# GLA on one core: a tile's two chunks issued side by side, samples in pairs of 32 rows

### What does this kernel compute?

```python
def gla_chunked(q, k, v, loga, s0, chunk):
    ...
    q_d = q * jnp.exp(b)
    k_d = k * jnp.exp(-b)
    causal = jnp.tril(jnp.ones((chunk, chunk), bool))
    attn = jnp.where(causal, jnp.einsum('bnchd,bnshd->bnhcs', q_d, k_d), 0.0)
    o_intra = jnp.einsum('bnhcs,bnshv->bnchv', attn, v)
    u = jnp.einsum('bnchd,bnchv->nbhdv', k * jnp.exp(b_last - b), v)
    decay = jnp.exp(jnp.moveaxis(b_last[:, :, 0], 1, 0))[..., None]

    def step(s, xs):
        d, uc = xs
        return d * s + uc, s

    s_final, s_prev = lax.scan(step, s0.astype(f32), (decay, u))
    o_inter = jnp.einsum('bnchd,nbhdv->bnchv', q_d, s_prev)
    return (o_intra + o_inter).reshape(B, T, H, DV), s_final
```

### What does the change do?

For a tile of two chunks, the two scores-times-values products are issued next to each other (array rows and output partitions 0 to 63 for one, 64 to 127 for the other), then one wait for the state that the second chunk needs, then the two queries-times-state products next to each other, as two column tiles of 128x64. For the samples, each of the eight products writes only the 32 output rows that hold its sequence, and products for the lower and the upper 32 rows alternate.

```diff
                         out = ps[:TS, 6, 0:DV]
                         pe.matmul(out, at[:TS, e % 2, :], gvs[:, :], start=True, stop=False)
-                        for b in range(DB):
-                            last = pe.matmul(out, qdm[:, TS * b:TS * b + TS], s0[:, b, :], start=False, stop=b == DB - 1)
+                        for b in range(DB // 2):
+                            for half in range(2):
+                                b2, rows = b + 4 * half, slice(32 * half, 32 * half + 32)
+                                last = pe.matmul(ps[rows, 6, 0:DV], qdm[:, TS * b2 + 32 * half:TS * b2 + 32 * half + 32],
+                                                 s0[:, b2, :], start=False, stop=b == DB // 2 - 1)
                         last.then_inc(ga_o, 1)
...
                         for c in range(2):
                             rows = slice(CH * c, CH * c + CH)
                             pe.matmul(ps[rows, 6, 0:DV], at[rows, e % 2, :], gv[rows, i, :], start=True, stop=False)
-                            chunk = 2 * (n - 1) + c
-                            pe.wait_ge(ga_s, 26 * h + chunk + 1)
+                        pe.wait_ge(ga_s, 26 * h + 2 * n)
+                        for c in range(2):
+                            rows, chunk = slice(CH * c, CH * c + CH), 2 * (n - 1) + c
                             last = pe.matmul(ps[rows, 6, 0:DV], gq[:, at0 + CH * c:at0 + CH * c + CH],
                                              sx[:, chunk % 4, :], start=False, stop=True)
                         last.then_inc(ga_o, 1)
```

### What did one profiled run look like?

How to read it: one execution, slowest core, us unless ns; L and a number is a source line. 1 busy time by engine, 2 the same in 40 slices (tenths; PEclk the granted TensorE clock), 3 DMA queues, 4 the chain that set the end, 5 groups by cost and what they waited for, 6 DMA issues and landing times.

```text
span 3001.0 us, 42303 instructions
## 1 busy us (share of the span) xinstructions
PE 2640.4 (88%) x15731; PEld 2270.3 (76%) x15731; DVE 1360.3 (45%) x2746; ACT 689.1 (23%) x1187; POOL 678.0 (23%) x515
## 2 busy tenths in 40 slices
PE   3968999988777888889969999596899999999996
PEld 3968889987666777767745464596899898989894
DVE  5047999993566764233333243522512223131316
ACT  2034121112234443122232231301221111111111
POOL 5211212220000100100010000031443333333343
PEclk9979999999899999999977696698999999999999
DMA  5142322224211101355442341432011111111101
GB/s 191 52 111 53 95 98 88 87 67 109 62 53 38 46 27 43 114 157 173 146 156 89 103 136 48 166 133 103 29 57 43 42 42 42 42 42 42 42 28 60
DMA packets 174266, 244.03 MB, mean 81 GB/s; under 512 B 44401, under 2 KB 150034, under 8 KB 164754
## 3 DMA queue, kind: packets, MB, share of 16 engines
q1 hardware_dynamic: 140498, 204.03, 21.2%
q10 hardware_dynamic: 33600, 37.80, 3.7%
HBM read 180.00 MB, written 59.08 MB: 80 GB/s over the span
## 4 chain that ended last, share of the span: by engine, by line
PE 59%; DVE 20%; issue 7%; ACT 4%; DMA 3%; DVEq 3%; SPq 2%; POOL 2%; ACTq 0%; POOLq 0%; PEldq 0%
DVE masks L1734 6%; PE ps L1251 4%; PE ps L1252 4%; PE ps L1253 4%; PE ps L1273 4%; PE ps L1272 4%; PE ps L1271 4%; DVE maskS L1734 3%; PE ps L865 2%; PE ps L866 2%; PE ps L867 2%; PE ps L787 2%; PE ps L788 2%; PE ps L789 2%; PE ps L1205 2%
## 5 line engine op out<-in xcount | busy, mean ns | idle before, releaser
L417 POOL TENSOR_TENSOR pool_go<-pool_go 128x1 f32<-128x1 f32 x73 | 15.9, 218 | 2083.9 <-PE ps L867 938.5
L2130 DVE TENSOR_TENSOR res<-res,ps 128x512 f32<-128x512 f32 (+1 forms) x270 | 184.8, 687 | 516.5 <-PE ps L1273 516.5
L422 POOL TENSOR_TENSOR w_lo<-raw,w_hi 128x512 fp32r<-128x512 f32 x292 | 378.0, 1327 | 10.5
L865 PE MATMUL ps<-xt_hi,w_hi 128*128 128x368 f32 x768 | 261.8, 341 | 5.7 <-ACT kT L1362 5.3
L1251 PE MATMUL ps<-xt_hi,w_hi 128*128 128x368 f32 x768 | 254.1, 331 | 3.8 <-SPq L374 3.8
L866 PE MATMUL ps<-xt_lo,w_hi 128*128 128x368 f32 x768 | 256.6, 334 | 0.0
L867 PE MATMUL ps<-xt_hi,w_lo 128*128 128x368 f32 x768 | 255.8, 333 | 0.0
L1252 PE MATMUL ps<-xt_lo,w_hi 128*128 128x368 f32 x768 | 254.4, 331 | 0.0
L1253 PE MATMUL ps<-xt_hi,w_lo 128*128 128x368 f32 x768 | 253.9, 331 | 0.0
L1271 PE MATMUL ps<-w_hi,a_hi 128*128 128x512 f32 (+1 forms) x576 | 227.0, 394 | 8.5 <-DVE res L2130 8.5
L1273 PE MATMUL ps<-w_lo,a_hi 128*128 128x512 f32 (+1 forms) x576 | 227.0, 394 | 0.0
(11 more groups left out here) (296 smaller groups left out, 6106.8 us busy)
## 6 DMA issues: line engine op xcount, KB each, us to landing
raw<-w_stream SPq DMA_DIRECT2D x73, 1024.0 KB, 5.0
kpg<-cache_k SPq DMA_DIRECT2D x128, 128.0 KB, 2.1
qT_d<-kT ACTq DMA_DIRECT2D x48, 184.0 KB, 1.9
gate_d<-kT ACTq DMA_DIRECT2D x48, 184.0 KB, 1.9
gst<-gate_d SPq DMA_DIRECT2D x16, 552.0 KB, 5.2
gvog_d<-kT ACTq DMA_DIRECT2D x64, 128.0 KB, 1.9
qraw<-qT_d SPq DMA_DIRECT2D x64, 128.0 KB, 2.9
vpg<-cache_v ACTq DMA_DIRECT2D x64, 128.0 KB, 2.7
```

The costliest lines, as they stand in the source:

```text
L422: last = pool.tensor_tensor(w_lo[:, s, part], raw[:, s, part], w_hi[:, s, part].bitcast(F32), ALU.subtract)
L865: pe.matmul(out, hi, xt_hi[:, k, cols], start=k == 0, stop=False)
```

### How long did it take before?

| | before |
|---|---|
| median of 3 runs | 2991.57 us |
| profiled execution, own time | 3002.93 us |
| its span in the profile | 3001.0 us |
| PE (TensorE matmul) busy | 2640.4 us, 88% |
| PEld (TensorE weight load) busy | 2270.3 us, 76% |
| DVE (VectorE) busy | 1360.3 us, 45% |
| ACT (ScalarE) busy | 689.1 us, 23% |
| mean granted clock of TensorE | 0.924 |

### What happened to the run time?

The kernel now needs 2.8% less time.

| | before | after |
|---|---|---|
| median | 2993.1 us (4 runs) | 2909.39 us (4 runs) |
| span of the profiled execution | 3001.0 us | 2902.4 us |
| PE busy | 2640.4 us | 2530.6 us |
| mean granted clock of TensorE | 0.924 | 0.949 |

The ratio is 0.9718, 95% interval 0.97 to 0.9736: 84 us less, where 60 were forecast.

The account below looks back on a forecast made before the run. TensorE was taken to bound the kernel where the change acts: 57 us from the tiles plus 10 from the samples, less about 7 for the new wait, net 60, giving 2932 us from 2991.6, expected between 2900 and 2962.

Parts of the forecast that it names:

- two products side by side to cost what one costs: Tile products of lines 1208 and 1205: each pair goes from 2 x 1.04 us to about 1.15 us, a factor of 0.55.
- forecast of 57 us for the tiles: Lines 1208 and 1205 hold TensorE for 127 us; pairing their products saves 45% of that, 57 us.
- granted clock of 0.50: TensorE in the GLA tiles: the clock stands at the 1.2 GHz level, on which the forecast time rests.
- some 90 us: GLA tiles: gain if denser array use or the shorter stretch leaves more tiles at 2.4 GHz; 35 us if fewer.
- fear that two products into one PSUM bank would not overlap: Paired tile products: without overlap in one bank, only part of the 57 us comes and the time is near 2965 us.
- the rival in which nothing overlaps: Tiles: bank 6 is shared; 32-row tiles and the new wait cost 0.3 us a tile, 10 us in all; slower, chance 0.03.
- The forecast for writing only 32 rows: Samples' eight products: their time is halved from 19.9 us to about 10, saving 10 us.
- gave back 7 us: First queries-times-state product waits for its own tile's state update, with little over 1 us instead of 3; costs about 7 us.

### Why was the prediction right in direction and too small?

**The main cause of the 84 us is TensorE's clock, and it is the order of the products that moved it.** In the kernel before, three of four heads ran their tiles at 1.2 GHz (granted clock 0.53 to 0.54 in them) although TensorE was busy for over 97% of that time. In the kernel after, the heads are at 0.86 to 0.95. A kernel with both products of each pair forced into the same part of the array, so that nothing overlaps, took 2925.8 us in the new order and 3013.5 us in the old one: 87.7 us for the order alone. At 2.4 GHz the new order by itself saves 0.28 us a tile (3.02 against 3.30 us), 9 us over 32 tiles; the rest is the clock. The 87.7 us is more than the whole change gained, because with the products in one place and the old order all four heads were slow, where the kernel before has three; why the fourth was slow there is open. Against the kernel before (2995.5 us beside it) the new order without overlap gains 70 us, and overlap adds 16.

**Which part of the order.** The two scores-times-values products next to each other are enough: with them together and the queries-times-state products apart the kernel took 2907.2 us, no different from the whole change. With the queries together and the scores apart it took 2981.3 us and stayed at 1.2 GHz in all heads. The number of changes between the array shapes is not what decides: with a small extra product that brings it back to that of the kernel before, the clock still came back in all heads (2925.4 us), though late in one. Nor do waits explain it: in both kernels without overlap TensorE was busy for over 96% of each head. What it is in two lone 64x64 products that keeps the clock down was not settled. The one head that ran at 2.4 GHz throughout before the change shows that the old order does not always lower it; the traces show only that once low it did not come back in the tiles of that head. One other execution of the kernel before took 2972.5 us at a mean clock of 0.937 (the others 2990 to 2998 us), about one more head at 2.4 GHz, if a head gains the 60.6 - 38.8 = 21.8 us seen here (an estimate).

**That the pairs overlap was right.** The prediction took two products side by side to cost what one costs. A pair takes 1.05 us at 1.2 GHz, one product took 1.04. Its forecast of 57 us for the tiles, at the clocks of before, holds as arithmetic: 24 tiles x (5.95 - 3.88) and 8 tiles x (3.30 - 2.24) are 58 us, with 3.88 us the tile after at 1.2 GHz (1627.38 to 1631.26). But no kernel ran with all the overlap and the clocks of before, and the order without any overlap already gained 70 us. With the clock already high, overlap of both pairs gave 16 us (from 2925.8 us without it to 2909.4), since each product costs about half as much there and the shorter tile met longer waits.

**The failed step is the clock.** The prediction took the granted clock of 0.50 in the tiles as given and put a change of it into the range, as a chance ("some 90 us"). It happened: 84 us, so that the time lay within the range is owed to that clause and not to the sum, which gave 60. The reason that the clause named, a denser use of the array, is not needed: the kernel without overlap is no denser, and its clock rose too. The trace of before had a hint, one head at 2.4 GHz with the same work in 38.8 us instead of 60.6, which the prediction did not use. Its fear that two products into one PSUM bank would not overlap was unfounded; the rival in which nothing overlaps and the time is 3002 us failed with it.

**The samples were over-priced.** The forecast for writing only 32 rows in each of their products was 10 us. With the old form put back alone the kernel took 2914.8 us, 5.4 us more and not clear of noise; its products take 3.67 instead of 1.92 us a head at 2.4 GHz, 7 us in all. The forecast halved the 19.9 us of before, part of which ran at 1.2 GHz (4 x 3.67 would be 14.7 us).

**The price of the new wait was set on the wrong wait.** The prediction gave back 7 us because the queries-times-state products now wait for the state update of their own tile. That wait is hidden: the weight load stands for 14.1 us (18.7 before), the matmuls for 0.1. What gave time back is the output bank. A tile now takes 2.24 us, while ScalarE's two staging buffers wait up to 5.1 us for a store. On the load queue's timeline in the last head, the next stores of the output (second line, eight of them) stand behind a load of 1 MB of weights, issued at 1746.96 us; the third line is ScalarE's wait for the first of them (start us, us, engine, line, names):

```profile
1746.96 0.33 SPq L480 DMA_DIRECT2D raw<-w_stream  x1
1747.34 21.19 SPq L721 DMA_DIRECT2D o_d<-ostg  x8
...
1752.79 0.38 ACT L1563 ACTIVATE zz<-ps 128x256 f32<-128x256 f32 x1 [5.08 <-DMA o_d<-ostg]
```

In each of the four heads the longest such wait of ScalarE (3.3, 5.0, 3.2 and 5.1 us) is for a store issued right behind that load. The stores of the output take 1.7 us to land at the median and 5.5 us at most.

PE stood for 11.2 us in six such waits (before: 0.6), and after waits of 3.55 and 3.60 us the next pairs ran at 1.2 GHz. With only the scores side by side, a tile takes 2.74 us, these waits are 3.1 us (next line), and the kernel is as fast (2907.2 us).

```profile
PE ps L1212 <- ACT ostg L1570: 3.1, 2, 2.8
```

So the overlap of the queries pair, half a microsecond a tile or 16 us in all, was given back: 8 us of it in these waits, the rest, as far as the traces tell, in the slow pairs behind them and in noise. That the weight load causes the delay is read from the order of the queue; moving it was not tried.

The Trainium skill, "TensorE: Matmul & The Clock Gate", Part 1, says that the low clock is the default and that activity releases it. The wait in front of the slow pairs agrees (3.55 us idle, then 1.12 us a pair instead of 0.65). But the advice of its section "Why this matters for your kernels", to keep TensorE busy without a break so that it reaches the high clock, was not enough here: before the change it was busy for 49.38 of 50.58 us of the first head's tiles at a granted clock of 0.53.

### What carries over to other kernels?

Look at the granted clock by stage before pricing a change on TensorE: a stage that is busy without a break can still run at half speed, and if a twin of it runs at full speed, the clock is the larger prize. Where small products of different shape alternate, group those of one shape first and measure; here grouping alone, without overlap, gained 70 us on the kernel before and overlap on top of it 16 us. When tiles get shorter, look next at the buffers behind them: two staging buffers that were ample at 5.95 us a tile stopped the engine at 2.24 (0.6 us of waits before, 11.2 after).

### What did the runs show of the hardware that was not expected?

- Two kernels with identical products in the same places of the array, differing in their order (and the waits that go with it), ran at granted clocks of 0.52 to 0.57 (3013.5 us) and 0.87 to 0.91 (2925.8 us) in the same heads; TensorE was busy for over 96% of the time in both.
- Two 64x64 products in opposite quarters overlap almost fully although both write PSUM bank 6 (at 2.4 GHz 0.65 us a pair, 0.57 us one alone, 1.01 us a pair in the same quarter). The Trainium skill, "TensorEngine Tiling (Array Packing)", Gotcha 1, says that different row tiles cannot use one bank at the same time; with different output partitions the measurement says they can.
- A change between 64x64 and 128x64 products cost about 0.19 us at 1.2 GHz and 0.13 us at 2.4 GHz, an estimate: two 64x64 products in a row in one quarter, followed by one change, take 1.89 and 1.01 us from start to start; two standing alone, each followed by a change, take 2 x 1.04 = 2.08 and 2 x 0.57 = 1.14 us.
